# A hybrid decoder layer on eight cores: first loads in halves, attention division in two parts, shift vector of the layer norm in PSUM

## The edit

It has three parts.

1. The pieces of the tokens are laid out in memory piece by piece, so that a partition's part of a piece is contiguous. The first two own pieces are loaded in two halves along the contraction (channels 0 to 511, then 512 to 1023). In the first piece the values of dilation 4, in the second these and the key and query tile, run their first four products on the first half, for all jobs, before the other four; each of these jobs keeps a PSUM bank meanwhile, and all eight banks rotate in this stage instead of four. These value jobs take one block of 256 columns each instead of two.
2. The deferred division is cut into `invert` (ScalarE) and `divide` (VectorE). `divide` comes after the filling work, and in the third group after the eviction of the accumulated outputs. In the first part of a head pair's first group all filling work comes behind `invert`.
3. The shift vector of the layer norm is copied by ScalarE into PSUM banks 4 and 5, and the last tile's two scaled outputs read it there. The output projection rotates over two bank pairs instead of three.

```diff
+def _by_piece(x):
+    return np.ascontiguousarray(x.reshape(4, 512, 8, 128).transpose(0, 3, 2, 1)).reshape(4, 128, 4096)
...
-        load_x(True, 0)
+        load_x(True, 0, 0)
+        load_x(True, 0, 1)
         load_next()
         load_next()
-        load_x(True, 1)
+        load_x(True, 1, 0)
+        load_x(True, 1, 1)
         load_x(True, 2)
...
-        rot = [[4, 5, 6, 7], 0]
+        rot = [list(range(8)), 0]
...
+            def matmuls(self, half=None):
+                if self.bank is None:
+                    self.bank = next_bank()
+                ks = ALLK if half is None else XH[half]
+                _, wres = weight(self.unit, 256)
+                for lhs, rhs, n, c0, pieces in self.parts():
+                    if half is not None:
+                        pieces = [(XPART[half], w) for _, w in pieces]
+                    proj(self.bank, lhs, rhs, n, c0=c0, reads=[wres] + pieces, ks=ks)
...
-            def finalize(m):
+            def invert(m):
...
+            def divide(m):
...
-                mid = (len(chunks[jj]) + 1) // 2
+                mid = 0 if ui == 0 and jj == 0 else (len(chunks[jj]) + 1) // 2
                 for fn in chunks[jj][:mid]:
                     fn()
                 late = ui == 2 and jj == 3 and s < 11
-                while deferred and not late:
-                    deferred.pop(0)()
+                now, deferred[:] = list(deferred), []
+                if not late:
+                    for inv, _ in now:
+                        inv()
                 for fn in chunks[jj][mid:]:
                     fn()
-                while deferred:
-                    deferred.pop(0)()
+                if late:
+                    for inv, _ in now:
+                        inv()
+                if ui != 2:
+                    for _, div in now:
+                        div()
                 for h in range(2):
                     uevac(jj, h, pv(jj, h))
                 if ui == 2:
-                    deferred.append(lambda jj=jj: finalize(jj))
+                    for _, div in now:
+                        div()
+                if ui == 2:
+                    deferred.append((lambda jj=jj: invert(jj), lambda jj=jj: divide(jj)))
...
         for w in range(4):
-            run(v_jobs(0, 1, [p4[2 * (w + 1)], p4[2 * (w + 1) + 1]]))
-            run([job(8.0, k_job, 0, 1 + w), job(8.0, q_job, 0, w)])
-            run(v_jobs(0, 0, [p1[1 + 2 * w], p1[2 + 2 * w]]))
+            pairs = [p4[2 * (w + 1) + i] for i in range(2)]
+            kq = [k_job(0, 1 + w), q_job(0, w)]
+            rest = [v_job(0, 0, p1[1 + 2 * w + i]) for i in range(2)]
+            if w < 2:
+                first = [v_job(0, 1, (blk,)) for p in pairs for blk in p]
+                first, rest = (first, kq + rest) if w == 0 else (first + kq, rest)
+                for half in range(2):
+                    for j in first:
+                        j.matmuls(half)
+                        if half:
+                            j.finish()
+            else:
+                rest = [v_job(0, 1, p) for p in pairs] + kq + rest
+            for j in rest:
+                j()
+        rot[0], rot[1] = [4, 5, 6, 7], 0
...
+        S.add("act", lambda e: e.activation(out=pp[2][:, :], in_=gb[:, DM:2 * DM], func=AF.Copy), reads=["gb"], writes=["gbq"], banks=[4, 5])
...
-            proj(2 * (t % 3) + hf, [mT[k][:, 128 * t:128 * (t + 1)] for k in range(8)], [wo[hf][:, k, :] for k in range(8)], 512,
+            proj(2 * (t % 2) + hf, [mT[k][:, 128 * t:128 * (t + 1)] for k in range(8)], [wo[hf][:, k, :] for k in range(8)], 512,
...
-                                                          in1=gb[:, DM + c0:DM + c0 + n], op0=ALU.mult, op1=ALU.add),
-                  reads=halves("ob", io, c0, n) + [("sd", i6, 2), "gb"], writes=halves("ob", io, c0, n))
+                                                          in1=pp[2][:, c0:c0 + n], op0=ALU.mult, op1=ALU.add),
+                  reads=halves("ob", io, c0, n) + [("sd", i6, 2), "gbq"], writes=halves("ob", io, c0, n), banks=[4, 5])
```

More of the change, by code:

```diff
@@ L39, in __init__ @@
         self.under = {}
+        self.parts = {}
     def over(self, new, old):
@@ L65, in need @@
                 deps[semkey] = val
+        reads = [q for r in reads for q in self.parts.get(r, (r,))]
         for r in reads:
@@ L202, in build @@
     nc = bass.Bass("TRN2", target_bir_lowering=False)
-    xh_d = nc.dram_tensor("xh", [8, 128, TOK], F32, kind="ExternalInput").ap()
-    xo_d = nc.dram_tensor("xo", [8, 128, TOK], F32, kind="ExternalInput").ap()
+    xh_d = nc.dram_tensor("xh", [4, 128, 4096], F32, kind="ExternalInput").ap()
+    xo_d = nc.dram_tensor("xo", [4, 128, 4096], F32, kind="ExternalInput").ap()
     xtok_d = nc.dram_tensor("xtok", [TOK, DM], F32, kind="ExternalInput").ap()
@@ L228, in build @@
         wr = [at(f"wr{i}", o_wr + 4096 * i, [128, UW], BF16) for i in range(NW0)]
-        xO = at("xO", take(32768), [128, 8, TOK], BF16)
+        xOk = at("xO", take(32768), [128, 8, TOK], BF16)
         xP = at("xP", take(32), [128, 8, 2], BF16)
         o_xh = take(32768)
-        xH = at("xH", o_xh, [128, 8, TOK], BF16)
+        xHk = at("xH", o_xh, [128, 8, TOK], BF16)
+        xO, xH = (t[:, :, :].rearrange("p k (w c) -> p w k c", c=512) for t in (xOk, xHk))
         aT = [at(f"aT{i}", take(4096), [128, TOK], BF16) for i in range(3)]
@@ L285, in build @@
         S = Sched(nc, esems, dsems)
-        n_xO = [("xO", w) for w in range(4)]
+        n_xO = [("xOa", 0), ("xOb", 0), ("xOa", 1), ("xOb", 1), ("xO", 2), ("xO", 3)]
         n_xH = [("xH", w) for w in range(4)]
@@ L325, in uses_of @@
             if u[0] == "v":
-                return len(vpairs(u[2]))
+                return len(vpairs(u[2])) + (4 if u[1:] == (0, 1) else 0)
             if u[0] == "qk":
@@ L357, in ktiles @@
                 n = min(512, -t0)
-                out.append((("xH", (TOK + t0) // 512), xH, TOK + t0, n, (t0 + 128 * d) // d))
+                w = (TOK + t0) // 512
+                out.append((("xH", w), xH[:, w, :, (TOK + t0) % 512:(TOK + t0) % 512 + n], n, (t0 + 128 * d) // d))
                 t0 += n
-            return out + [(("xO", w), xO, 512 * w, 512, 128 + 512 * w // d) for w in range(4)]
+            return out + [(("xO", w), xO[:, w, :, :], 512, 128 + 512 * w // d) for w in range(4)]
         def vblock(g, b):
@@ L369, in vblock @@
                 st, src, nm = (kb - 1) * 128 * d + r, xO, "xO"
-            end = st + 127 * d + 1
-            return [(nm, i) for i in range(st // 512, (end - 1) // 512 + 1)], src, slice(st, end, d)
+            if d == 16:
+                return [(nm, w) for w in range(4)], [(xHk if kb == 0 else xOk)[:, k, r:TOK:16] for k in range(8)]
+            w, c = divmod(st, 512)
+            return [(nm, w)], [src[:, w, k, c:c + 127 * d + 1:d] for k in range(8)]
         def vpairs(g):
@@ L377, in vpairs, with load_x @@
             return [(b, b + 1) for b in range(0, NBLK[g], 2)]
[L380 to L385, removed]
+        for w in range(2):
+            S.parts[("xO", w)] = [("xOa", w), ("xOb", w)]
+        def load_x(own, i, half=None):
+            t, src, nm = (xO, xo_d, "xO") if own else (xH, xh_d, "xH")
+            k0, nk = (0, 8) if half is None else (4 * half, 4)
+            if half is not None:
+                nm += "ab"[half]
+            S.add("pool", lambda e: [e.dma_start(out=t[:, i, k0:k0 + nk, :],
+                                                 in_=src[i][:, 512 * k0:512 * (k0 + nk)].rearrange("p (k c) -> p k c", c=512))],
                   writes=[(nm, i)], dma=f"{nm}{i}")
@@ L412, in next_bank, with proj @@
             return b
-        def proj(bank, lhs, rhs, n, c0=0, reads=()):
+        def proj(bank, lhs, rhs, n, c0=0, reads=(), ks=None):
             def fn(e):
                 inst = None
-                for k in range(len(lhs)):
+                for k in ks or range(len(lhs)):
                     inst = e.matmul(ps[bank][:, c0:c0 + n], lhs[k], rhs[k], start=(k == 0), stop=(k == len(lhs) - 1))
@@ L420, in proj, with __init__, finish, __call__ @@
             S.add("pe", fn, reads=list(reads), banks=[bank])
+        ALLK, XH, XPART = range(8), (range(0, 4), range(4, 8)), ("xOa", "xOb")
+        class Proj:
+            def __init__(self, cost, unit, parts, evict):
+                self.cost, self.unit, self.parts, self.evict, self.bank = cost, unit, parts, evict, None
+            def matmuls(self, half=None):
[4 more added lines that the diff above has]
+                for lhs, rhs, n, c0, pieces in self.parts():
+                    if half is not None:
+                        pieces = [(XPART[half], w) for _, w in pieces]
+                    proj(self.bank, lhs, rhs, n, c0=c0, reads=[wres] + pieces, ks=ks)
+            def finish(self):
+                used(self.unit)
+                self.evict(self.bank)
+            def __call__(self):
+                self.matmuls()
+                self.finish()
@@ L423, in v_job @@
```

(83 more changed lines are left out.)

## The program it belongs to

```python
proj = x @ w_in                      # 1024 -> 10752 columns
# mixer B: 3 head groups, (window, dilation) in (128,1),(512,4),(2048,16), 8 heads of 64
#   softmax over the window; the groups are mixed by their softmax denominators
att    = sum(mix[..., None] * outs)            # divided by the summed denominators
y_att  = (att * silu(g_att)) @ w_att_out
# mixer A: gated causal convolution over 3 taps
y_conv = (b_c * conv3(c_c * h_c) * silu(g_conv)) @ w_conv_out
merged = sigmoid(g_c) * y_conv + sigmoid(g_a) * y_att
out    = merged @ w_o
y      = layer_norm(2**0.25 * x + out, ln_g, ln_b)
```

## The kernel as it stood

| what | value |
|---|---|
| time, median of 3 runs | 934.45 us (934.17 to 934.82) |
| time of the profiled execution | 934.91 us |
| its span, slowest core | 933.4 us (930.8 to 933.4 over the cores) |
| TensorE matmuls busy | 902.7 us, 97% of the span |
| VectorE busy | 464.9 us, 50% |
| ScalarE busy | 370.7 us, 40% |
| GpSimd busy | 73.0 us, 8% |
| moved by DMA | 55.83 MB, mean 60 GB/s |

### One profiled run, no edit

One profiled execution on the slowest core, in us unless ns is written; L12 is line 12 of the kernel. 1 busy time (PEld: TensorE's weight loads), 2 busy tenths in 40 slices (PEclk: granted clock), 3 DMA queues, 4 the chain that ended last, 5 costly groups with the idle time before them and its releaser, 6 DMA issues.

```text
span 933.4 us, 15614 instructions; the slowest of 8 cores (930.8 to 933.4 us)
## 1 busy us (share of the span) xinstructions
PE 902.7 (97%) x5904; PEld 501.7 (54%) x5904; DVE 464.9 (50%) x666; ACT 370.7 (40%) x545; POOL 73.0 (8%) x84
## 2 busy tenths in 40 slices
PE   2999999999999999999999999999999999999995
PEld 1787765458685866555544444444444444444442
DVE  3223454744465644664675455544833333333676
ACT  0102348852565335856662222222322222222575
POOL 4000000000000000000000000000000000000266
PEclk9999999999999999999999999999999999999998
DMA  9996112111200212111222122122196222200284
GB/s 130 159 165 90 24 24 34 25 23 24 47 13 1 41 29 35 23 20 28 46 46 46 25 44 46 25 39 40 24 195 162 35 38 39 40 1 1 97 287 181
DMA packets 21642, 55.83 MB, mean 60 GB/s; under 512 B 1728, under 2 KB 9920, under 8 KB 21184
## 3 DMA queue, kind: packets, MB, share of 16 engines
q0 software_dynamic: 16528, 36.97, 25.1%
q1 hardware_dynamic: 4752, 17.33, 5.3%
q10 hardware_dynamic: 288, 0.52, 0.1%
HBM read 83.39 MB, written 8.39 MB: 98 GB/s over the span
## 4 chain that ended last, share of the span: by engine, by line
PE 94%; DMA 2%; DVE 1%; issue 1%; ACT 1%; DVEq 0%; POOL 0%; ACTq 0%; POOLq 0%
PE pp L418 87%; PE pp L611 4%; PE pp L583 3%; DMA xO<-xo 2%; DVE ys L775 0%; ACT PT L589 0%; ACT Uacc L639 0%; DVE ob L833 0%; DVE PT L598 0%; DVE rz L643 0%; DVE Uacc L632 0%; ACT rz L641 0%; DVE ob L813 0%; ACT junk L792 0%; DVE aT L647 0%
## 5 line engine op out<-in xcount | busy, mean ns | idle before, releaser
L418 PE MATMUL pp<-xO,wr 128*128 128x512 bf16 x2432 | 538.8, 379 | 0.0
L418 PEld LDWEIGHTS pp<-xO,wr 128*128 128x128 bf16 x2432 | 234.8, 98 | 280.4 <-issue 4.2
L589 ACT ACTIVATE PT<-pp 128x1024 bf16<-128x1024 f32 x96 | 93.0, 1021 | 95.4 <-PE pp L583 87.7
L418 PE MATMUL pp<-wr,xO 128*128 128x256 bf16 x768 | 88.8, 278 | 17.1 <-DMA xO<-xo 17.1
L418 PEld LDWEIGHTS pp<-wr,xO 128*128 128x128 bf16 x768 | 81.7, 120 | 23.2 <-issue 17.2
L436 DVE CAST V<-pp 128x512 bf16<-128x512 f32 (+1 forms) x70 | 47.8, 683 | 93.0 <-PE pp L418 93.0
L338 POOL DMA_DIRECT2D wr<-ws x54 | 29.0, 537 | 758.1 <-PE pp L418 601.0
L749 DVE TENSOR_TENSOR mS<-pp,gcS 128x512 f32<-128x512 f32 x32 | 22.1, 691 | 116.1 <-PE pp L418 116.1
L632 DVE TENSOR_TENSOR Uacc<-Uacc,pp 128x512 f32<-128x512 f32 x64 | 52.8, 867 | 51.9 <-PE pp L611 51.6
L598 DVE TENSOR_TENSOR PT<-PT,mk_bf 128x1024 bf16<-128x1024 bf16 x96 | 65.4, 690 | 25.7 <-ACT PT L589 23.6
L452 ACT ACTIVATE KT<-pp 128x512 bf16<-128x512 f32 x72 | 41.5, 582 | 75.9 <-PE pp L418 75.7
(11 more groups left out here) (57 smaller groups left out, 661.4 us busy)
## 6 DMA issues: line engine op xcount, KB each, us to landing
wr<-ws POOLq DMA_DIRECT2D x42, 512.0 KB, 5.4
xt<-xtok SPq DMA_DIRECT2D x16, 512.0 KB, 5.4
out<-ob SPq DMA_DIRECT2D x15, 512.0 KB, 3.2
xO<-xo POOLq DMA_DIRECT2D x4, 1024.0 KB, 27.1
xH<-xh POOLq DMA_DIRECT2D x4, 1024.0 KB, 56.5
wr<-ws POOLq DMA_DIRECT2D x8, 384.0 KB, 5.5
wo<-wo POOLq DMA_DIRECT2D x2, 1024.0 KB, 19.6
wr<-ws POOLq DMA_DIRECT2D x4, 256.0 KB, 4.2
```

Of the source, the lines that this page charges most:

```text
L418: inst = e.matmul(ps[bank][:, c0:c0 + n], lhs[k], rhs[k], start=(k == 0), stop=(k == len(lhs) - 1))
L589: S.add("act", lambda e: e.activation(out=PT[h][:, :], in_=pp[h][:, :], func=AF.Exp), writes=[("PT", h)], banks=[2 * h, 2 * h + 1])
```

## Forecast, written ahead of the run

TensorE was taken to bound the kernel, busy 902.7 of 933.4 us. Start, middle and end summed as 934.45 - 4.0 - 1.5 - 0.4 = 928.6 us, 8 in 10 between 926.0 and 931.8.

## Measured

New time over old: 0.9973, so close to no change.

The changed kernel takes 932.09 us (median of 10 runs) against 934.56 us before (10 runs), a ratio of 0.9973 with a 95% interval of 0.9964 to 0.9983: 2.5 us faster, where 5.9 us were forecast. Two of the ten runs, at 1061 and 1107 us, had a lower granted clock on one die, and such slow runs are left out of every ratio and mean of cores here. The profiled execution took 932.53 us with a span of 931.0 us on its slowest core, core 0 (929.3 to 931.0 over the cores); before, the slowest was core 5 with 933.4 us. The metric goes by the slowest core; the mean of the cores over all runs whose cores are on record fell from 931.95 to 929.74 us, by 2.2 us.

A forecast was written before the change was run, and what follows sets the result against it.

The forecast's parts named there:

- The start: Start of the kernel: halving the first 1 MB piece lets TensorE begin sooner; 4.0 us saved, between 3.2 and 4.5.
- the size: Start: first 32 products took 6.34 us; the 16 after the second half cost 1.8 us if the pace has risen.
- The second piece is in time: Start: TensorE should not wait for the next piece, as it did not once before; halving covers that too.
- a way to slower: Start: two extra GpSimd issues, 0.9 us each, and smaller transfers delay the third piece; with fewer banks about 937 us; slower 0.04.
- The middle: Attention stretch: the cut division wins from 2.6 us of waits for VectorE and 0.5 us behind the accumulators; 1.5 us taken.
- The end: Last two scaled outputs: 1.04 us each with the shift in SBUF against 0.75 with a PSUM vector; about 0.4 us saved.
- Two bank pairs instead of three: Output projection: costs nothing, as a tile's residual is read about 1.8 us after its products, the next but one starting 3.46 behind.

## Afterwards

### Why the prediction was wrong: only the start gained, and less

**The main cause.** The 2.5 us come from the halved first loads. With whole first pieces, everything else of the change kept, the kernel took 934.78 us, ratio to before 1.0003 (0.9993 to 1.0013). The other two parts add nothing: the stretch from the first score matmul to the output projection went from 786.19 to 786.44 us, and that from there to the end from 65.47 to 65.64 us. The forecast had given them 1.9 us of its 5.9.

**The start, forecast 4.0 us, measured 2.46 on the mean of the cores.** The forecast was that half of the first 1 MB piece lands 4 to 5 us sooner, that 16 of the first 32 products run before the second half lands, and that nothing behind them has to wait. The first steps held. The first matmul went from 15.97 to 12.13 us, and the second half landed at 15.98 us, about when the whole piece had (15.83; all means of the eight cores). So the wait of 0.58 us for the second half was in the forecast. Two terms failed.

First, the size was worked out from one row: on core 5 the first 32 products took 6.34 us. That core had the latest first load (17.11 us) and the slowest of these products. Counted to the start of the next work and with the wait left out, TensorE was through them in 5.57 us before and 5.70 us after on the mean: core 5 gained by pace (6.17 to 5.13 us), core 0 lost (5.08 to 6.41). They were done 5.90 us sooner on core 5, but 3.14 us sooner on the mean.

Second, the weights of the key and query tiles, next in line, were given no wait at all. They land at 19.03 us, much as before (18.86). TensorE used to come to them at 21.53 us, when they had long landed; now it is ready at 18.39 us and waits, 0.76 us on the mean. TensorE's timeline after, core 5, shows both waits (start us and us, the idle time in brackets):

```profile
11.56 3.22 PE L434 MATMUL pp<-wr,xO 128*128 128x256 bf16 x16 [11.56 <-DMA xO<-xo]
15.47 1.91 PE L434 MATMUL pp<-wr,xO 128*128 128x256 bf16 x16 [0.68 <-DMA xO<-xo]
18.76 3.61 PE L434 MATMUL pp<-xO,wr 128*128 128x512 bf16 x16 [1.38 <-DMA wr<-ws]
```

The second piece is in time, as forecast: no core waits for it. Before, core 5 did not wait for it either, but two others did, 1.35 and 0.23 us. For the third piece one core waits 1.14 us. That piece has two more issues ahead of it on GpSimd and lands at 35.65 us on the mean instead of 34.78; the forecast had named this as a way to slower. The sum is 3.14 less 0.76 and 0.14, plus 0.20 of old waits, 2.44 us, against the 2.46 measured. The profile names VectorE's eviction for the wait of 1.14 us, but that job's bank had been emptied by 32.1 us and its weights were in use since 12.4 us, while the piece landed at 37.55 us, just before the job's start at 37.89.

Halving brought no more bytes: in the first 79 us the queues of core 0 moved 149 GB/s before and 147 after, with the DMA engines' share at 1.04 and 1.05. Dividing a load changed what came first, not how much came. The page "DMA: Bandwidth & Descriptors" of the Trainium skill, section Specifications, puts the limit of a core's memory at about 358 GB/s; these loads read 4 bytes (float32) for each 2 that land (bfloat16), so 147 GB/s landed is an estimate of 294 GB/s read, 82% of that limit, and no run here shows which limit it is.

**The middle, forecast 1.5 us, measured 0.25 us lost.** The forecast was that the division, cut in two, wins part of TensorE's 3.1 us of waits for VectorE. That part was right: with the cut division and the fillers in their old place, the kernel took 930.7 us, and the stretch is 1.19 us shorter than with the division whole (786.37 to 785.18). What was not priced is the other half of the edit. Where all fillers stand behind the inversions, ScalarE evicts no key tile until two exponentials (1.94 us) and four inversion steps (2.84 us) are done, while only four banks rotate there; the second attention product waits 1.65 us for a bank, twice in the kernel. That costs 1.26 us (785.18 to 786.44) and takes the gain back; the other 0.18 us of the 0.25 stay open. The step that failed is the treatment of the edit as pure gain, looking at VectorE's waits and not at what ScalarE would now evict later. This is the largest miss of the three.

**The end, forecast 0.4 us, measured 0.17 us lost.** The last scaled outputs did become shorter, 2.08 to 1.41 us, and the last store was issued 0.77 us sooner. The end did not move with it. The forecast took what those outputs save for time at the end; that step failed. The store of the tile before, whose issue ends at the same moment after the output projection's start as ever (60.42 us before, 60.43 after), begins a drain of 1 MB that fills all DMA engines. Before, on core 5, it ran so (the stretch, its length, the busy time of TensorE, its weight load, VectorE, ScalarE and GpSimd, the granted clock, the DMA share and GB/s):

```profile
929.00:930.00 1.00, 0.00 (x0) 0.00 (x0) 0.11 (x1) 0.00 (x0) 0.00 (x0) 0.50 1.05 418
930.00:931.00 1.00, 0.00 (x0) 0.00 (x0) 0.00 (x0) 0.00 (x0) 0.00 (x0) 0.50 0.97 361
```

The last tile's stores only join it. With GpSimd's addition for the tile before the last left out, so that its store is issued 1.82 us sooner, the end came 1.5 us earlier; with the shift read from SBUF again it moved by less than 0.01 us.

**Two bank pairs instead of three** were forecast to cost nothing, and that held: the stretch was 65.64 us with either.

### What to carry to other kernels

A wait of zero on a load says only that its reader came later, not by how much. When the reader is moved forward, read from the trace when each next transfer lands, weights included, and take the smaller gain; and read it on several cores, because the slowest core before was the one whose first load landed last. When work is moved ahead on an in-order engine, price what now stands behind it, here the evictions that free PSUM banks; and at the end of a kernel look for the store that starts the last drain, not for the instruction that ended last.

### What the runs showed of the hardware that was not expected

The forecast took the two last scaled outputs, 2.08 us together with the shift vector in SBUF, for 1.04 us each, against 0.75 with a vector in PSUM. In fact the vector in SBUF cost the first output 0.7 us more and the second none. The chain (start us, us) and the tile view (ns, shortest, median, longest) of the kernel before, core 5, and of the changed kernel with the shift vector in SBUF again, core 0, where L911 is the scaled output:

```profile
927.03 1.42 DVE ob L833
L833 DVE SCALAR_TENSOR_TENSOR ob<-ob,sd,gb_sb x2: 737/1078/1419, 927.0 to 928.4; 128x512 f32<-128x512 f32 x2
```

```profile
923.75 1.43 DVE ob L911
L911 DVE SCALAR_TENSOR_TENSOR ob<-ob,sd,gb_sb x2: 741/1083/1425, 923.8 to 925.1; 128x512 f32<-128x512 f32 x2
```

After the change, with the vector in PSUM, core 0:

```profile
924.48 0.75 DVE ob L912
L912 DVE SCALAR_TENSOR_TENSOR ob<-ob,sd,pp x2: 743/746/748, 924.5 to 925.1; 128x512 f32<-128x512 f32 x2
```

The first output takes 1.42 us with both tensors in SBUF while GpSimd is at its last addition (it began at 925.54 and took 2.35 us, to 927.89), and 0.75 us with one of them in PSUM while GpSimd works as before. The second, when GpSimd is done, takes 0.74 us with both in SBUF. The Trainium skill's page "SBUF — State Buffer", section "SBUF: two separate sides", says that VectorE with two SBUF inputs and a GpSimd operation that reads SBUF exclude each other for a whole instruction. This agrees: 1.42 us is the 0.86 us until GpSimd's end and some 0.6 us of work.

The 0.17 us that the end of the kernel grew goes with the halved loads and not with the shift vector: with whole first pieces that stretch was 65.49 us, with the old shift 65.64 us. What in the two extra transfers of the start lengthens the end stays open.
